# Gathering the experts' outputs one place sooner and spreading the last place with a weight matrix

**Profile.** How to read it: one execution, slowest core, us unless ns; L and a number is a source line. 1 busy time by engine, 2 the same in 40 slices (tenths; PEclk the granted TensorE clock), 3 DMA queues, 4 the chain that set the end, 5 groups by cost and what they waited for, 6 DMA issues and landing times.

```text
span 1771.4 us, 24042 instructions
## 1 busy us (share of the span) xinstructions
PE 1639.5 (93%) x7218; PEld 1267.2 (72%) x7218; DVE 711.6 (40%) x1363; ACT 796.6 (45%) x982; POOL 1423.5 (80%) x1579
## 2 busy tenths in 40 slices
PE   7899999999989798999999978899899999999976
PEld 5667777788867677777788767678675887666654
DVE  3595754201027667733100059175445221222225
ACT  4534444444434344534444435345323444555542
POOL 6778798799977796878999958777564778999992
PEclk9989999999989799999999989998999999999997
DMA  5543344555544343445555544655255767999980
GB/s 205 189 144 130 119 155 140 173 188 178 185 148 143 119 139 107 136 138 166 186 188 178 182 142 140 245 189 198 94 209 216 258 221 276 385 380 384 385 297 25
DMA packets 94056, 340.01 MB, mean 192 GB/s; under 512 B 10272, under 2 KB 14896, under 8 KB 93520
## 3 DMA queue, kind: packets, MB, share of 16 engines
q1 hardware_dynamic: 90656, 318.79, 52.0%
q10 hardware_dynamic: 2160, 15.90, 2.5%
q0 software_dynamic: 1152, 4.19, 0.7%
HBM read 326.24 MB, written 25.19 MB: 198 GB/s over the span
## 4 chain that ended last, share of the span: by engine, by line
POOL 54%; PE 23%; issue 20%; DMA 1%; DVE 1%; POOLq 1%; ACT 0%; DVEq 0%; SPq 0%; ACTq 0%
POOL w_lo L1507 52%; PE bank L1011 7%; PE bank L1039 6%; PE bank L1008 5%; PE bank L535 3%; POOL w_lo L1514 1%; PE bank L1054 1%; DVE x L2192 0%; DMA rows_by_expert<-gates,tiny 0%; POOLq L1502 0%; PE bank L1025 0%; DMA gates<-rows_by_expert 0%; PE bank L966 0%; DMA raw<-outputs_by_expert,tiny 0%; PE bank L564 0%
## 5 line engine op out<-in xcount | busy, mean ns | idle before, releaser
L1507 POOL TENSOR_TENSOR w_lo<-raw,w_hi 128x256 fp32r<-128x256 f32 x1416 | 1063.3, 788 | 243.2 <-ACT w_hi L1146 242.1
L535 PE MATMUL bank<-w_hi,hT 128*128 128x512 f32 x2240 | 742.8, 414 | 60.4 <-POOL w_lo L1507 29.5
L1146 ACT ACTIVATE w_hi<-raw 128x1024 fp32r<-128x1024 f32 x356 | 376.5, 1058 | 588.1 <-PE bank L535 411.0
L535 PEld LDWEIGHTS bank<-w_hi,hT 128*128 128x128 f32 x2240 | 429.5, 196 | 174.6 <-POOL w_lo L1507 35.5
L535 PE MATMUL bank<-w_lo,hT 128*128 128x512 f32 x1120 | 455.9, 407 | 0.0
L1514 POOL TENSOR_TENSOR w_lo<-arena,w_hi 128x1024 fp32r<-128x1024 f32 x146 | 345.4, 2393 | 58.7 <-ACT w_hi L1146 58.5
L535 PEld LDWEIGHTS bank<-w_lo,hT 128*128 128x128 f32 x1120 | 219.0, 196 | 54.3
L1146 ACT ACTIVATE w_hi<-arena 128x1024 fp32r<-128x1024 f32 x146 | 154.3, 1058 | 115.7 <-PE bank L1011 58.8
L832 PE MATMUL bank<-w_hi,mixT 128*128 128x512 f32 x352 | 110.8, 396 | 4.0 <-DVE mixT L1895 4.0
L1039 PE MATMUL bank<-w_hi,mixT 128*128 128x512 f32 x320 | 107.3, 416 | 0.2 <-POOL w_lo L1514 0.2
L535 PE MATMUL bank<-w_hi,mixT 128*128 128x512 f32 x304 | 98.2, 404 | 7.7 <-DVE xn L1861 2.0
(11 more groups left out here) (354 smaller groups left out, 1931.6 us busy)
## 6 DMA issues: line engine op xcount, KB each, us to landing
raw<-in_stream SPq DMA_DIRECT2D x356, 512.0 KB, 3.3
arena<-in_experts SPq DMA_DIRECT2D x192, 512.0 KB, 6.4
rows_by_expert<-in_blank ACTq DMA_DIRECT2D x18, 512.0 KB, 5.2
gates<-rows_by_expert SPq DMA_DIRECT2D x12, 512.0 KB, 5.7
outputs_by_expert<-xn SPq DMA_DIRECT2D x12, 512.0 KB, 5.6
arena<-in_stream SPq DMA_DIRECT2D x10, 512.0 KB, 6.1
gates<-rows_by_expert SPq DMA_DIRECT2D x3, 1024.0 KB, 4.9
outputs_by_expert<-xn SPq DMA_DIRECT2D x3, 1024.0 KB, 5.1
```

Of the source, the lines that this page charges most:

```text
L535: mm = pe.matmul(LIN[t][:, :], lhs[:, a, k0 + k, t * P:(t + 1) * P], w[:, k, :], start=(k0 + k == 0 and n == 0), stop=(k0 + k == nk - 1 an ...
L1146: act.activation(w_hi[:, s, :], src, ACT.Copy).then_inc(s_hi, 1)
L1507: part = nc.gpsimd.tensor_tensor(w_lo[:, i, c], raw[:, i, c], w_hi[:, i, c].bitcast(F32), ALU.subtract)
```

**Timings so far.**

| what | value |
|---|---|
| time, median of 3 runs | 1767.31 us (1765.33 to 1767.56) |
| profiled execution, its own time | 1773.4 us |
| profiled execution, its span | 1771.4 us |
| TensorE matmul busy | 1639.5 us (93%) |
| GpSimd busy | 1423.5 us (80%) |
| ScalarE busy, VectorE busy | 796.6 us (45%), 711.6 us (40%) |
| chain that ended last | GpSimd 54%, TensorE 23%, issue 20% of the span |

**Reference program.**

```python
def hier_moe(h, w_rg, b_rg, w_re, b_re, w_gate, w_up, w_down):
    ...
    e_w = jax.nn.softmax(e_val, axis=-1) * g_pw              # two weights per token
    expert_id = g_sel * MOE_EXPERTS_PER_GROUP + e_idx        # two of 16 experts per token
    combine = jnp.sum(jax.nn.one_hot(expert_id, MOE_EXPERTS, dtype=F32) * e_w[..., None], axis=-2)
    out = jnp.zeros_like(h)
    for e in range(MOE_EXPERTS):
        he = jax.nn.silu(h @ w_gate[e]) * (h @ w_up[e])
        out = out + combine[..., e:e + 1].astype(h.dtype) * (he @ w_down[e])
    return out

def second_block(...):
        ...
        x = x + hier_moe(h2, ...)
        x = x + jax.nn.sigmoid(x @ w_ple_gate[i]) * (p[i] @ w_ple_proj[i])
    return rms_norm_2(x, final_norm_g)
```

**Change tried.** Four things. The projection's two quarters and the last place's second pair of down quarters join WHOLE, so they are no longer split. GpSimd waits for the stores of places 0 to 13 alone and gathers ahead of its remaining subtractions; rows that belong to the last place are gathered from rows of zeros instead, 128 rows further (two more blank blocks are written ahead). The gathered rows are weighted by ScalarE into PSUM and added into x by VectorE. The last place is not stored: VectorE makes a matrix of weights by token and row behind the weighting of the dense expert, TensorE turns it at place 5, and at the end four float32 matmuls with the copied output spread it to the tokens; VectorE adds these into x.

```diff
 WHOLE = frozenset([gate_up_at(-1, g) + j for g in range(2) for j in range(4)]
-                  + [gate_up_at(p, g) + j for p in range(WIDE, POSITIONS) for g in range(2) for j in (1, 3)])
+                  + [gate_up_at(p, g) + j for p in range(WIDE, POSITIONS) for g in range(2) for j in (1, 3)] + list(PROJ_AT)
+                  + [down_at(POSITIONS - 1, 1) + n for n in range(2)])
...
 # SyncE
-            for i in range(4):
+            for i in range(2):
                 expert_load(GATE_AT + i, stream[FRONT_Q + 2 + i])
             outputs_store(POSITIONS - 2)
-            for i in range(4, 8):
+            for i in range(2, 8):
                 expert_load(GATE_AT + i, stream[FRONT_Q + 2 + i])
-            outputs_store(POSITIONS - 1)
...
 # TensorE
+            def last_turned():
+                pe.wait_ge(s_lastw, 1)
+                b = tr_bank()
+                for t in range(TT):
+                    mm = pe.transpose(b[:, t * P:(t + 1) * P], last_by_token[:, t, :], ident)
+                mm.then_inc(s_tr, 1)
+            def projected(n):
+                s = PROJ_AT[n]
+                pe.wait_ge(s_slot[s % DEPTH], 16 * (s // DEPTH + 1))
+                w = slot(s).rearrange("p (k n) -> p k n", k=QK)
+                for t in range(TT):
+                    claim(t, "act")
+                    for k in range(QK):
+                        mm = pe.matmul(LIN[t][:, :], pT[:, k, t * P:(t + 1) * P], w[:, k, :], start=(k == 0), stop=(k == QK - 1))
+                    if t == 0:
+                        mm.then_inc(s_lin, 1)
+                mm.then_inc(s_whole, 1)
+            def last_spread():
+                pe.wait_ge(s_ycopy, POSITIONS)
+                pe.wait_ge(s_added, 4 * TT)
+                for n in range(2):
+                    for t in range(TT):
+                        pe.matmul(AB[(2 * n + 2 + t) % 4][:, :], last_T[:, t * P:(t + 1) * P],
+                                  staged(POSITIONS - 1)[:, 0, n * 512:(n + 1) * 512], start=True, stop=True,
+                                  skip_group_check=True).then_inc(s_last, 1)
...
                 free.clear()
-                product(cqT, QK, "act")
+                projected(0)
                 for n in range(2):
                     expert_down(POSITIONS - 1, 1, n)
-                product(cqT, QK, "act")
+                projected(1)
+                last_spread()
...
 # ScalarE
-                hidden_split(POSITIONS - 1)
+                act.wait_ge(s_tr, tr.up())
+                act.activation(last_he.rearrange("p k t -> p (k t)"), TR[(tr.n - 1) % 2][:, 0:QK * P], ACT.Copy).then_inc(s_th, 1)
                 for n in range(2):
                     ahead(PROJ_AT[n])
...
+                    if n == 0:
+                        for i in range(4 * TT):
+                            c, t, h = i // 4, i // 2 % 2, i % 2
+                            if h == 0:
+                                act.wait_ge(s_back[c * TT + t], 16)
+                            if i >= 2:
+                                act.wait_ge(s_added, i - 1)
+                            w = tiny[:, 906 + 2 * c + t:907 + 2 * c + t]
+                            act.activation(AB[2 + h][:, :], back[c * TT + t][:, h * 512:(h + 1) * 512], ACT.Copy,
+                                           scale=w).then_inc(s_weighed, 1)
+                        act.wait_ge(s_whole, whole_before(down_at(POSITIONS - 1, 1) + 2))
+                        for i in range(2):
+                            y = act.activation(staged(POSITIONS - 1)[:, 0, i * 512:(i + 1) * 512], AB[i][:, :], ACT.Copy)
+                        y.then_inc(s_ycopy, 1)
-                high()
...
 # GpSimd
-            for q in range(FRONT_Q, split_before(GATE_AT + 1)):
+            for q in range(FRONT_Q, split_before(down_at(POSITIONS - 1, 0) + 2)):
                 low(q)
             for i in range(2):
-                pool.wait_ge(s_ystore[i], 16 * ((POSITIONS + 1 - i) // 2))
+                pool.wait_ge(s_ystore[i], 16 * ((POSITIONS - i) // 2))
             for c in range(2):
                 for t in range(TT):
                     nc.gpsimd.indirect_dma_start(
                         back[c * TT + t], None, y_rows,
-                        bass.IndirectOffsetOnAxis(ap=addr[:, c * TT + t:c * TT + t + 1], axis=0)).then_inc(s_back[c * TT + t], 16)
-            for q in range(split_before(GATE_AT + 1), ALL_SPLIT):
+                        bass.IndirectOffsetOnAxis(ap=back_addr[:, c * TT + t:c * TT + t + 1], axis=0)).then_inc(s_back[c * TT + t], 16)
+            for q in range(split_before(down_at(POSITIONS - 1, 0) + 2), ALL_SPLIT):
                 low(q)
...
 # VectorE, in place()
+                own(dve.tensor_scalar(last_rel, place_rows, float(first_row(POSITIONS - 1)), float(P), ALU.is_ge, ALU.mult))
+                own(dve.tensor_tensor(last_rel, last_rel, place_rows, ALU.add))
+                own(dve.tensor_copy(back_addr, last_rel))
+                own(dve.tensor_scalar(last_rel, place_rows, -float(first_row(POSITIONS - 1)), None, ALU.add))
...
+            def last_weights():
+                for t in range(TT):
+                    dve.tensor_scalar(last_by_token[:, t, :], row_tab, last_rel[:, t:t + 1], w1[:, t, :], ALU.is_equal, ALU.mult)
+                    own(dve.tensor_scalar(last_part, row_tab, last_rel[:, TT + t:TT + t + 1], w2[:, t, :], ALU.is_equal, ALU.mult))
+                    i = dve.tensor_tensor(last_by_token[:, t, :], last_by_token[:, t, :], last_part, ALU.add)
+                    if t == 0:
+                        own(i)
+                i.then_inc(s_lastw, 1)
...
                 weigh()
+                last_weights()
                 made(-1, 1)
...
-                hidden_rest(POSITIONS - 1)
-                outputs_read(POSITIONS - 1)
+                dve.wait_ge(s_th, th.up())
+                tr.up()
+                dve.memset(tc(1006), 0.0).then_inc(s_td, 1)
+                for i in range(4 * TT):
+                    t, h = i // 2 % 2, i % 2
+                    dve.wait_ge(s_weighed, i + 1)
+                    v = x[:, t, h * 512:(h + 1) * 512]
+                    dve.tensor_tensor(v, AB[2 + h][:, :], v, ALU.add).then_inc(s_added, 1)
+                    if i == 3:
+                        dve.wait_ge(s_added, 4)
+                dve.wait_ge(s_added, 4 * TT)
                 for n in range(2):
-                    for c, w in enumerate((w1, w2)):
-                        for t in range(TT):
-                            if n == 0:
-                                dve.wait_ge(s_back[c * TT + t], 16)
-                            v = x[:, t, n * 512:(n + 1) * 512]
-                            i = dve.scalar_tensor_tensor(v, back[c * TT + t][:, n * 512:(n + 1) * 512], w[:, t, :], v, ALU.mult, ALU.add)
-                            if c == 0 and t == 1:
-                                own(i)
+                    for t in range(TT):
+                        dve.wait_ge(s_last, 2 * n + t + 1)
+                        v = x[:, t, n * 512:(n + 1) * 512]
+                        i = dve.tensor_tensor(v, AB[(2 * n + 2 + t) % 4][:, :], v, ALU.add)
                     i.then_inc(s_x, 1)
```

More of the change, by code:

```diff
@@ L64 @@
 ROUTED_ROWS = SLOT_ROWS + SEQ
+BACK_ROWS = ROUTED_ROWS + P
 C_ID, C_MASK, C_QMASK, C_RET = 0, 128, 384, 512
 C_COS, C_SIN, C_END = C_RET + 4 * SEQ, C_RET + 4 * SEQ + 128, C_RET + 4 * SEQ + 256
-C_BEFORE, C_ALL, C_UP, C_DOWN, C_ROUTE = C_RET, C_RET + P, C_RET + 2 * P, C_RET + 2 * P + 16, C_RET + 2 * P + 32
+C_BEFORE, C_ALL, C_UP, C_DOWN, C_ROW, C_ROUTE = (
+    C_RET, C_RET + P, C_RET + 2 * P, C_RET + 2 * P + 16, C_RET + 2 * P + 32, C_RET + 3 * P + 32)
 L_N1, L_N2, L_QN, L_KI, L_MN, L_RN, L_CW, L_KV, L_IB, L_UK, L_UV, L_END = (
@@ L307, in program @@
         s_oh = sem("choices_ready")
+        s_lastw = sem("last_place_weights")
+        s_last = sem("last_place_spread")
+        s_weighed = sem("rows_back_weighted")
+        s_added = sem("rows_back_added")
         s_addr = sem("addresses_ready")
@@ L347, in program @@
         dense_w = tiny[:, 292:294]
+        back_addr = tiny[:, 614:618].bitcast(mybir.dt.int32)
+        last_rel = tiny[:, 618:622]
+        row_tab = cst[:, C_ROW:C_ROW + P]
+        last_T = logits[:].rearrange("p h w -> p (h w)")[:, D:D + SEQ]
+        last_by_token = bflat[:, 2 * D + 512:2 * D + 512 + SEQ].rearrange("p (t s) -> p t s", t=TT)
+        last_part = bflat[:, 2 * D + 512 + SEQ:2 * D + 512 + SEQ + P]
+        pT = wexp[:].rearrange("p s w -> p (s w)")[:, 512:512 + QK * SEQ].rearrange("p (k t) -> p k t", k=QK)
+        last_he = wexp[:].rearrange("p s w -> p (s w)")[:, 1024:1024 + QK * P].rearrange("p (k t) -> p k t", k=QK)
+        LAST_AT = 5
         before_tab, all_tab = cst[:, C_BEFORE:C_BEFORE + P], cst[:, C_ALL:C_ALL + P]
@@ L1034, in expert_down @@
                         pe.wait_ge(s_flush, flushed_before(p))
+                s = down_at(p, g) + n
+                if s in WHOLE:
+                    pe.wait_ge(s_slot[s % DEPTH], 16 * (s // DEPTH + 1))
```

(59 more changed lines are left out.)

**Effect.** Run time stayed within half a per cent, down by 0.35%.

| | before | after |
|---|---|---|
| time, median of 20 runs | 1768.29 us (1764.55 to 1772.87) | 1762.05 us (1757.95 to 1774.29) |
| ratio after to before, 95% interval | | 0.9965 (0.9954 to 0.9977) |
| profiled execution: its time, its span | 1773.4, 1771.4 us | 1758.97, 1756.8 us |

The change makes the kernel faster by 6.2 us, 0.35%. The two profiled executions stand 14.6 us apart in their spans, because that of before took 5 us more than the median of its kernel and that of after 3 us less; stretches have to be compared, not spans.

The account below looks back on a forecast made before the run. At the end of the experts everything was taken to wait for the last place's store, then the gather. Transposes 8.3 us earlier and 2.4 us of clock give 10.7, less 0.8 is 9.9 us: 1757.4 us, between 1754 and 1762.5.

Parts of the forecast that it names:

- a gather that starts 13 us earlier: End of the experts: GpSimd's gather starts at about 1705.5 us in place of 1718.50, after the last place's first down quarters.
- a TensorE that no longer stands idle: Ahead of the transposes of x: TensorE's 12.46 us idle goes; the transposes start near 1722.3 us, 8.3 us earlier.
- small costs at the front: Ahead of the end: about 0.8 us for four tiny steps before the dense expert's first half and two transposes at place 5.
- gather and weighting: End of the experts: takes 12.1 us as before, so places 0 to 13 are in x at 1717.6 us.
- copies and spreading matmuls: After the last down quarters: about 1.3 us to copy the last place, then four spreading matmuls, 3.4 us.
- four pairs of unsplit matmuls: Projection and last down quarters on TensorE: pairs of 1.72 us replace twelve split matmuls each, ending near 1718 us as before.
- The clock: Gate's first matmuls after the transposes of x: TensorE's clock should not fall, 2.4 us more gained.
- The end in sum: End of the kernel: 10.7 us gained, before 0.8 us of costs is taken off.
- the feared case: Weight matrices: six VectorE steps meet GpSimd's subtractions, 13.6 us against slack near 4.2, giving back 9.4 us: 1767 us.

**Why the prediction was right, and where its terms were off.**

**The direction and the main cause.** The prediction was 1757.4 us, 9.9 us less than before, from a gather that starts 13 us earlier, a TensorE that no longer stands idle, and small costs at the front. The kernel took 1762.05 us, 6.2 us less, inside the forecast range of 1754 to 1762.5, close to its slow end. The cause is the earlier gather: without waiting for the last place's store, and behind five subtractions fewer on GpSimd, it starts 12.9 us earlier (17.7 in place of 30.7 us behind the same rounding by ScalarE), and the wait of TensorE ahead of the transposes of x, 12.46 us, shrinks to 2.75 us ahead of the spreading matmuls. With the last place stored and gathered with the others again, and the unsplit quarters and ScalarE's weighting kept, the kernel took 1770.1 us, 0.9998 of before (0.9981 to 1.0015), and TensorE waited 12.56 us again.

Two things held the gather back. Before, GpSimd was busy with subtractions until 1717.39 us and the last place's store landed at 1718.24: dropping the store alone could have brought the gather forward by 1.1 us (from 1718.50 to 1717.39), fewer subtractions alone by 0.3 us (to 1718.24). Of the five subtractions that no longer stand ahead of the gather, the unsplit quarters save four, and one, for the gate's first quarter, was moved behind it. With the last place stored and gathered as before but the quarters unsplit, GpSimd had subtracted by 1707.15 us and then stood idle for 11.36 us until the store had landed: there the store alone held the gather. So the unsplit quarters bring little by themselves, and the dropped store needs them or the new order to bring much. That is read from the traces: the early gather with all quarters split was not run.

**The term that was mis-sized: gather and weighting.** It was taken as the 12.1 us of before. From the first gather to the last addition it took 15.4 us (1700.24 to 1715.61): the first tile landed after 8.7 us in place of 4.2, and from there the weighting took 6.7 us in place of 7.9. The gathers landed 8.5 us after their issue (median), against 5.3 and 5.7 us before, because the gather now starts at 1700.24 us, right behind and among six weight quarters of 0.5 MB for the gate, which SyncE issued from 1694.85 to 1701.18 us; before, no transfer was left in flight by then. With the last four of these loads held until the gathered rows were in, landing fell to 6.0 us and the end of the kernel became 2.2 us shorter. The Trainium skill, in DMA: Bandwidth & Descriptors, section Issuing engines are not separate DMA queues, says that transfers issued by different engines run on the same 16 DMA engines; the trace agrees, with the 8.5 us beside loads and 6.0 us with four of them out of the way.

**Weighting and spread.** Before, VectorE's first weighted addition took 3.96 us while GpSimd subtracted, and one without that company 0.75 us. In the new way ScalarE weights into PSUM in 0.70 us and VectorE adds from PSUM in 0.70 us, also while GpSimd subtracts (until 1711.98 us). The pairs hand over to each other through two PSUM banks and need 1.5 us for a gathered tile, while the gathers were issued 1.3 us apart: behind the first landing, the weighting sets the pace. The copies and spreading matmuls took 1.0 and 3.7 us, 4.7 forecast and 4.7 measured, but the copies ran beside the last addition and ended 0.3 us behind it. The forecast counted four pairs of unsplit matmuls for the projection and the last down quarters; it is six, three groups of 3.6 us in place of 36 split matmuls. That costs nothing: TensorE is through with them 30.7 us behind that rounding by ScalarE, 30.3 before, and then waits for the weighting.

**The clock.** Forecast was 2.4 us from a TensorE that is not slowed. The granted clock stays at 1.00 (2.4 GHz) until TensorE's last matmul; before, it was 0.50 (1.2 GHz) from 1722 to 1738 us, after TensorE had stopped. The gate's first twelve matmuls took 3.07 us in place of 5.17, and the way to them from the start of the transposes of x 2.15 us in place of 3.56. With both, from the start of these transposes to the end of the span it is 37.3 us in place of 40.8, 3.5 us saved. Not all of that is clock: before, VectorE was still adding gathered rows until 1733.3 us; with the store and the late gather put back but ScalarE still weighting, that way took 2.66 us at the clock of 0.50.

**The end in sum.** 12.9 us from the earlier start, less 7.1 us for a longer way to the transposes (19.2 in place of 12.1), plus 3.5 us behind them: 9.3 us, against 10.7 forecast.

**The costs at the front.** Forecast were 0.8 us; 1.1 us are seen in the trace: 0.5 us between the placing and place 0's first rows, and 0.6 us at place 5, where the change adds two transposes and a copy (16.75 us in place of 16.13 from one group of row transposes to the next, and as before ahead of it). In all four kernels that were run with this front the second part is 0.6 us, while the first ranges from 0.1 to 0.8 us, so 0.7 to 1.4 us in all. The six VectorE steps for the weight matrices took 1.8 us, far from the 13.6 us of the feared case: GpSimd had just paused. Three steps ahead of them, which read two operands from SBUF while it subtracted, took 2.2 to 2.3 us each, though they are 128x2 in size. The Trainium skill, in SBUF — State Buffer, section SBUF: two separate sides, says that a VectorE operation with two SBUF inputs and a GpSimd operation that reads SBUF exclude each other for a whole instruction; the trace agrees, 2.28 us beside a subtraction of 2.4 us and 0.29 us for the larger 128x128 addition without one.

**What stays open.** The stretches add up to 9.3 - 1.1 = 8.2 us, the median says 6.2 us, with an interval of the ratio that reaches from 4.1 to 8.1 us. Single executions differ by more than this gap: the same matmuls around the router took 8.7 us at the full granted clock and 12.1 us in executions where it fell, and kernels with the same front met either. With the front of the change alone, the ratio to before was 1.0002 (0.9985 to 1.0018), so a larger cost at the front is not shown. Whether the 2 us are scatter or something that one profile of each kernel misses, the runs don't settle.

**What to carry to other kernels.**

When the last of many equal stages stands alone ahead of a gather, take it out of the gather's way: fetch what is ready and carry the last stage over by a small matmul, so that its store and the wait for it leave the path. Price a transfer that is moved earlier by what is in flight at its new place, not by its landing time at the old one; holding back loads that are not needed yet gave another 2.2 us of the trace here. And compare a change of half a per cent by stretches between the same events, not by the spans of two executions.

**What the runs showed that was not expected.**

- TensorE's granted clock fell in the router's stretch, between 1325 and 1330 us, in two of five profiled executions (0.58 and 0.53), and not in the other three (1.00); in both, the same matmuls took 12.1 us in place of 8.7. These two are the kernels that keep the end of the kernel before, far behind that stretch; whether that is chance, five executions don't show.
- Gathers issued by GpSimd landed in 4.2 to 5.7 us with no weights in flight, in 6.0 us with two quarters issued just ahead of them, in 8.5 to 8.7 us with six.
